# The last expert pair's weights in eight parts per matrix, and six of its eight output sums begun by an identity product

**Trace summary.** One profiled execution on the slowest core, in us unless ns is written; L12 is line 12 of the kernel. 1 busy time (PEld: TensorE's weight loads), 2 busy tenths in 40 slices (PEclk: granted clock), 3 DMA queues, 4 the chain that ended last, 5 costly groups with the idle time before them and its releaser, 6 DMA issues.

```text
span 788.1 us, 9116 instructions
## 1 busy us (share of the span) xinstructions
PE 703.7 (89%) x3786; PEld 382.2 (48%) x3786; DVE 305.3 (39%) x578; ACT 175.8 (22%) x311; POOL 46.6 (6%) x50
## 2 busy tenths in 40 slices
PE   3889999989995399999787999999999998998894
PEld 1568787457784234443333434444443443453442
DVE  3442362375786503333304233333323332322326
ACT  4323353515324011110110102101110110110104
POOL 0006600000000000000000000000000000000000
PEclk9889999999999589999996999999999999999997
DMA  9991331797027849999996899999999999999962
GB/s 333 388 382 53 107 106 66 304 387 303 10 107 300 379 162 429 423 431 397 430 404 261 323 407 430 425 427 424 426 431 425 425 427 427 426 427 426 427 283 106
DMA packets 38857, 261.23 MB, mean 331 GB/s; under 512 B 4002, under 2 KB 4386, under 8 KB 26016
## 3 DMA queue, kind: packets, MB, share of 16 engines
q1 hardware_dynamic: 34560, 250.64, 77.5%
q0 software_dynamic: 2480, 6.16, 2.0%
q10 hardware_dynamic: 1776, 3.84, 1.3%
HBM read 260.76 MB, written 4.20 MB: 336 GB/s over the span
## 4 chain that ended last, share of the span: by engine, by line
PE 73%; DMA 17%; DVE 6%; ACT 2%; issue 1%; DVEq 0%; SPq 0%; POOLq 0%
PE bank L854 24%; PE bank L585 18%; DMA ring<-in_w 12%; PE bank L863 12%; PE bank L871 3%; PE bank L872 2%; DMA x_rows<-mid 2%; PE bank L537 2%; PE bank L828 2%; PE bank L843 1%; DVE x L1593 1%; DMA xg_rows<-x_rows,keep 1%; DMA after<-in_b_mod 1%; PE bank L846 1%; PE bank L711 1%
## 5 line engine op out<-in xcount | busy, mean ns | idle before, releaser
L854 PE MATMUL bank<-ring,low 128*64 128x512 f32 x1024 | 230.7, 604 | 14.0 <-DMA ring<-in_w 11.3
L854 PEld LDWEIGHTS bank<-ring,low 128*64 128x64 f32 x1024 | 77.8, 139 | 157.0 <-issue 157.0
L1593 DVE TENSOR_TENSOR x<-x,bank 128x512 f32<-128x512 f32 x136 | 84.4, 681 | 84.8 <-PE bank L872 83.0
L863 PE MATMUL bank<-ring,low 128*64 128x512 f32 x512 | 113.4, 595 | 1.0 <-DVE x L1593 0.9
L863 PEld LDWEIGHTS bank<-ring,low 128*64 128x64 f32 x512 | 36.2, 137 | 66.1 <-issue 64.5
L1583 DVE SCALAR_TENSOR_TENSOR y_raw<-bank,keep,g2b 128x512 f32<-128x512 f32 x32 | 24.0, 751 | 88.5 <-PE bank L863 88.5
L1643 DVE TENSOR_TENSOR low<-low,bank 128x512 f32<-128x512 f32 x16 | 11.0, 688 | 115.4 <-PE bank L854 115.4
L871 PE MATMUL bank<-y_hi,slot_tok 128*128 128x512 f32 x128 | 53.7, 420 | 0.2 <-DVE y_lo L1588 0.2
L872 PE MATMUL bank<-y_lo,slot_tok 128*128 128x512 f32 x128 | 50.5, 394 | 0.0
L1255 ACT COPY low<-bank 128x512 f32<-128x512 f32 x16 | 9.4, 586 | 177.2 <-PE bank L836 177.2
L585 PE MATMUL bank<-h_hi,w_hi 128*128 128x512 f32 x96 | 40.3, 419 | 6.2 <-DVE w_lo L1331 3.3
(11 more groups left out here) (246 smaller groups left out, 809.3 us busy)
## 6 DMA issues: line engine op xcount, KB each, us to landing
ring<-in_w SPq DMA_DIRECT2D x99, 2048.0 KB, 21.4
ring<-in_w_mod SPq DMA_DIRECT2D x12, 2048.0 KB, 14.9
ring<-in_w_in SPq DMA_DIRECT2D x4, 2048.0 KB, 17.7
ring<-in_w_out SPq DMA_DIRECT2D x2, 2048.0 KB, 12.8
x<-in_x SPq DMA_DIRECT2D x4, 512.0 KB, 6.0
after<-in_b_mod POOLq DMA_DIRECT2D x1, 2048.0 KB, 7.7
x_rows<-mid ACTq DMA_DIRECT2D x4, 512.0 KB, 11.4
out<-x SPq DMA_DIRECT2D x4, 512.0 KB, 2.6
```

The lines of the kernel that those rows point to most:

```text
L854: last = mm(bk[e * CAP:(e + 1) * CAP, :], xb[:, k, e * CAP:(e + 1) * CAP], unit(n % SLOTS, KD)[:, k, :], start=k == 0, stop=k == KD - 1)
L863: last = mm(bk[e * CAP:(e + 1) * CAP, :], hid_t[:, k, e * CAP:(e + 1) * CAP], unit(n % SLOTS, KF)[:, k, hf * 512:(hf + 1) * 512], start=k ...
L1593: return v.tensor_tensor(acc[:, t, c], acc[:, t, c], bk[:, :], ALU.add)
```

**Old kernel.**

- median of the runs: 788.41 us
- the profiled execution's own time: 789.94 us
- its span, first to last instruction: 788.1 us
- PE / DVE / ACT busy, share of the span: 89% / 39% / 22%
- chain that ended last, by engine: PE 73%, DMA 17%, DVE 6%, ACT 2%
- mean granted TensorE clock: 0.95

**Task.**

```python
hid = silu(xb @ w1[e]) * (xb @ w3[e])       # w1, w3: 1024 x 512 for each expert
y   = (hid @ w2[e]) * wt[:, None]           # w2: 512 x 1024
x   = x + g2 * moe                          # moe: the two weighted y of each token
out = x * rsqrt(mean(x * x) + EPS) * final_g
```

**Patch.** For the last pair alone, w1, w3 and w2 are each loaded in 8 DMAs of 512 KB: four parts by the slices k, each for one expert and then the other. PE waits for the parts one by one. Three of the sums of the pair before (groups 4, 5, then 6 and 7) are placed between the four parts of the w3 product. The down product goes by slices k on the outside, so both halves of its columns end together.

Six of the last eight sums begin with a matmul of the identity with `acc`, so that the bank holds the whole sum; three of these products stand ahead of the transposes of the hidden rows, three behind the down product. DVE no longer adds these six groups to `acc`; it adds groups 5 and 7. ACT squares each half for itself, the six out of PSUM, and adds the two halves' sums through the bias of an Identity and of the root. The final multiply goes by halves, six of them with a source in PSUM. The core of the diff (constants, semaphores and the unchanged lines left out):

```diff
+            def last_units(i):
+                n0 = FIRST[PAIRS - 1] + 2 * i
+                w, kk = ((w1_r, KD), (w3_r, KD), (w2_r, KF))[i]
+                slot_used_up(n0 - SLOTS)
+                slot_used_up(n0 + 1 - SLOTS)
+                for j in range(PARTS):
+                    k = slice(j * kk // PARTS, (j + 1) * kk // PARTS)
+                    for e in range(2):
+                        sp.dma_start(unit((n0 + e) % SLOTS, kk)[:, k, :], w[:, 2 * PAIRS - 2 + e, k, :]).then_inc(last_landed[i][j], 16)
...
-            for n in range(SLOTS, len(UNITS)):
+            def last_units(i):
+                n0 = FIRST[PAIRS - 1] + 2 * i
+                w, kk = ((w1_r, KD), (w3_r, KD), (w2_r, KF))[i]
+                slot_used_up(n0 - SLOTS)
+                slot_used_up(n0 + 1 - SLOTS)
+                for j in range(PARTS):
+                    k = slice(j * kk // PARTS, (j + 1) * kk // PARTS)
+                    for e in range(2):
+                        sp.dma_start(unit((n0 + e) % SLOTS, kk)[:, k, :], w[:, 2 * PAIRS - 2 + e, k, :]).then_inc(last_landed[i][j], 16)
+            for n in range(SLOTS, FIRST[PAIRS - 1]):
...
+            for i in range(3):
+                last_units(i)
...
+            FINAL_BANKS = (CA, G0, G1, A1, A3, TB, Y1, Y0)
...
+            def last_pair():
+                p = PAIRS - 1
+                n0 = FIRST[p]
+                xb = xg[:, p % 2]
+                def up_part(i, j):
+                    pe.wait_ge(last_landed[i][j], 32)
+                    n = KD // PARTS
+                    return up_product(n0, xb, i, range(j * n, (j + 1) * n))
+                def combine(g):
+                    if g >= 4:
+                        pe.wait_ge(acc_done, 8 * p - 8 + (g - 3))
+                    combine_group(g, (p - 1) % BUFS, y_hi, y_lo, SUM_BANKS[g % 4]).then_inc(c_done, 1)
+                def sum_so_far(i):
+                    g = HALVES_FIRST[i]
+                    mm(FINAL_BANKS[i][:, :], ident, acc[:, g // 2, (g % 2) * 512:(g % 2 + 1) * 512], start=True, stop=False)
+                pe.wait_ge(xg_ready, 2 * p + 2)
+                pe.wait_ge(w_ready, p + 1)
+                pe.wait_ge(sil_ready, p)
+                for j in range(PARTS):
+                    last = up_part(0, j)
+                last.then_inc(a_done, 1)
+                pe.wait_ge(yl_ready, 2 * p)
+                pe.wait_ge(pt_ready, p + 1)
+                pe.wait_ge(hidt_ready, p)
+                for g in range(4):
+                    combine(g)
+                pe.wait_ge(hid_ready, p)
+                for j in range(PARTS):
+                    last = up_part(1, j)
+                    if j < PARTS - 1:
+                        for g in ((4,), (5,), (6, 7))[j]:
+                            combine(g)
+                last.then_inc(a_done, 1)
+                pe.wait_ge(acc_done, 8 * p)
+                for i in range(3):
+                    sum_so_far(i)
+                pe.wait_ge(hid_ready, p + 1)
+                turn_hid().then_inc(t_done, 1)
+                pe.wait_ge(hidt_ready, p + 1)
+                for k in range(KF):
+                    pe.wait_ge(last_landed[2][k], 32)
+                    for hf in range(2):
+                        for e in range(2):
+                            r = slice(e * CAP, (e + 1) * CAP)
+                            last = mm((Y0, Y1)[hf][r, :], hid_t[:, k, r], unit((n0 + 4 + e) % SLOTS, KF)[:, k, hf * 512:(hf + 1) * 512],
+                                      start=k == 0, stop=k == KF - 1)
+                        if k == KF - 1:
+                            last.then_inc(y_done, 1)
+                pe.wait_ge(sil_ready, p + 1)
+                for i in range(3, 6):
+                    sum_so_far(i)
+                for i, g in enumerate(HALVES_FIRST):
+                    if i % 4 == 0:
+                        pe.wait_ge(yl_ready, 2 * p + 1 + i // 4)
+                    t, c = g // 2, slice((g % 2) * 512, (g % 2 + 1) * 512)
+                    s_ = slot_tok[:, p % BUFS, t * P:(t + 1) * P]
+                    mm(FINAL_BANKS[i][:, :], s_, y_hi[:, c], start=i >= 6, stop=False)
+                    mm(FINAL_BANKS[i][:, :], s_, y_lo[:, c], start=False, stop=True).then_inc(c_done, 1)
...
+            def square(i):
+                g = HALVES_FIRST[i]
+                t, hf = g // 2, g % 2
+                c = slice(hf * 512, (hf + 1) * 512)
+                act.wait_ge(c_done, 8 * (PAIRS - 1) + i + 1)
+                if i >= 6:
+                    act.wait_ge(fin_added, i - 5)
+                src = FINAL_BANKS[i][:, :] if i < 6 else acc[:, t, c]
+                a(h2[:, t, c], src, ACT.Square, accum_out=half_ssq[:, t, hf:hf + 1]).then_inc(fin_ssq, 1)
             for t in range(NT):
-                act.wait_ge(acc_done, 8 * (PAIRS - 1) + HALVES_FIRST.index(2 * t + 1) + 1)
-                a(h2[:, t, :], acc[:, t, :], ACT.Square, accum_out=ssq[:, t:t + 1]).then_inc(fin_ssq, 1)
-                act.wait_ge(fin_ssq, t + 1)
-                a(rstd[:, t:t + 1], ssq[:, t:t + 1], ACT.Sqrt, bias=col["eps"], scale=1.0 / D).then_inc(fin_std, 1)
+                square(t)
+            act.wait_ge(fin_ssq, NT)
+            a(half_ssq[:, :, 0], half_ssq[:, :, 0], ACT.Identity, bias=col["eps"], scale=1.0 / D).then_inc(fin_sum, 1)
+            act.wait_ge(fin_sum, 1)
+            for t in range(NT):
+                square(NT + t)
+                act.wait_ge(fin_ssq, NT + t + 1)
+                a(rstd[:, t:t + 1], half_ssq[:, t, 1:2], ACT.Sqrt, bias=half_ssq[:, t, 0:1], scale=1.0 / D).then_inc(fin_std, 1)
...
+            def last_pair():
+                p = PAIRS - 1
+                add_up(p, range(8))
+                dve.wait_ge(a_done, 2 * p + 2)
+                dve.wait_ge(sil_ready, p + 1)
+                v.tensor_tensor(hid, sil, A3[:, :], ALU.mult).then_inc(hid_ready, 1)
+                for hf in range(2):
+                    dve.wait_ge(y_done, 2 * p + 1 + hf)
+                    weighted(y_raw, p % BUFS, hf).then_inc(yf_ready, 1)
+                for hf in range(2):
+                    dve.wait_ge(yh_ready, 2 * p + 1 + hf)
+                    low_part(y_lo, y_raw, y_hi, hf).then_inc(yl_ready, 1)
+            for p in range(PAIRS - 1):
                 pair(p)
                 if p == XPAIR:
                     further_rounds(dve, extra_round)
-            for i, g in enumerate(HALVES_FIRST):
+            last_pair()
+            FINAL_BANKS = (CA, G0, G1, A1, A3, TB, Y1, Y0)
+            def last_add(i):
                 dve.wait_ge(c_done, 8 * (PAIRS - 1) + i + 1)
-                add_group(g, EXTRA_BANKS[i]).then_inc(acc_done, 1)
+                add_group(HALVES_FIRST[i], FINAL_BANKS[i]).then_inc(fin_added, 1)
             dve.wait_ge(tail_in, 16)
             for t in range(NT):
+                if t < 2:
+                    last_add(6 + t)
                 dve.wait_ge(fin_std, t + 1)
                 v.reciprocal(rstd[:, t:t + 1], rstd[:, t:t + 1]).then_inc(fin_rec, 1)
                 dve.wait_ge(fin_rec, t + 1)
-                v.scalar_tensor_tensor(acc[:, t, :], acc[:, t, :], rstd[:, t:t + 1], tail_fg,
-                                       ALU.mult, ALU.mult).then_inc(fin, 1)
+                for hf in range(2):
+                    i = HALVES_FIRST.index(2 * t + hf)
+                    c = slice(hf * 512, (hf + 1) * 512)
+                    src = FINAL_BANKS[i][:, :] if i < 6 else acc[:, t, c]
+                    ins = v.scalar_tensor_tensor(acc[:, t, c], src, rstd[:, t:t + 1], tail_fg[:, c], ALU.mult, ALU.mult)
+                ins.then_inc(fin, 1)
```

More of the change, by code:

```diff
@@ L62 @@
 BUFS = 4
+PARTS = 4
 SC = dict(c=(0, 8), bmod=(8, 24), pscale=(24, 28), bgk=(28, 32), ng=(32, 33), eps=(33, 34))
@@ L265, in build @@
         rank_pair = take(NT * 2).rearrange("p (t e) -> p t e", t=NT)
+        half_ssq = rank_pair
         decay = take(4 * NCH).rearrange("p (a c) -> p a c", a=4)
@@ L360, in build @@
             "extra_transposed extra_hidt extra_down extra_yf extra_yh extra_yl extra_combined extra_end lists_chain")
-        fin_table, tail_in, fin_ssq, fin_std, fin_rec, fin, stored = sems(
-            "fin_table tail_in fin_ssq fin_std fin_rec fin stored")
+        fin_table, tail_in, fin_ssq, fin_std, fin_rec, fin, stored, fin_sum, fin_added = sems(
+            "fin_table tail_in fin_ssq fin_std fin_rec fin stored fin_summed fin_added")
+        last_landed = [[sem(f"last_landed{i}_{j}") for j in range(PARTS)] for i in range(3)]
         block = ctx.enter_context(nc.Block())
@@ L847, in slots_to_partitions, with up_product @@
                 return last
-            def up_product(n0, xb, w):
+            def up_product(n0, xb, w, ks=range(KD)):
                 bk = (A1, A3)[w]
-                for k in range(KD):
+                for k in ks:
                     for e in range(2):
@@ L1007, in _ @@
             pe.wait_ge(listed, 1)
-            for p in range(PAIRS):
+            for p in range(PAIRS - 1):
                 pair(p)
```

(7 more changed lines are left out.)

**Estimate beforehand.** Pairs wait for weights until the last pair, where PE's path and then DVE's multiplies bind. Terms: 0 up to D plus 1.6 us behind it, added to the 788.41 median, gives 790.0 us; range 787.6 to 792.6.

**Effect.** The edit hardly moved the run time (+0.32%).

The changed kernel took 792.54 us (median of 20 runs) against 789.62 us for the kernel before (median of 20): the ratio is 1.0032 with a 95% interval of 1.0020 to 1.0044, so 1.6 to 3.5 us slower. The forecast was 1.6 us slower in a range of about -0.8 to +4.2. In absolute times it was 790.0 us in a range of 787.6 to 792.6, so the measured time lies just inside the upper end. Part of that is the kernel before: its median was 788.41 us in the three runs known at the forecast and is 789.62 in 20.

A forecast was written before the change was run, and what follows sets the result against it.

The forecast's parts named there:

- D: Start of the last down product; 765.42 us before, forecast 765.3, the same within 0.1.
- The loads: Last pair's 24 small loads: rate between 388 and 427 GB/s, no loss taken; 2.9 us more at 388, covered.
- w2's slack: Last down product: w2's last part expected near 764, wanted at 770.6, so 6.6 us to spare.
- The start of w1's product: Last pair on PE: starts at 743.1 us, 7.02 behind the start of the previous pair's down product.
- R: Start of the down product of the pair before the last, 736.11 us before; the point times are counted from.
- the sums between w3's parts: Inside the last w3 product: 7.02 plus 1.96 for four sums plus 0.2 us for restarts, ending at 761.3.
- more waits on PE: Rival: some twelve new semaphore waits among PE's parts and sums cost 0.2 us each, D 2.4 later, 792.4; 13%.
- The identity products: Three on PE ahead of the transposes, 0.87 us each, 2.6 on the path; DVE's multiply hides only the first.
- cheap: Rival: identity products step 0.23 us, three take 0.7 and hide under DVE's multiply; D 1.8 earlier, end 787.9; 10%.
- The first square: ACT behind the last down product: starts at D + 10.35 instead of D + 12.33, 2.0 us won.
- The half squares: ACT at the end: eight halves at 0.72 us each, putting the first reciprocal at D + 14.7 instead of D + 13.95.
- DVE's tile: Final multiplies: DVE sets the pace, two halves at a 0.64 step plus 0.19, 1.47 us a tile.

The follow-up runs named there:

- head: The change without identity products, ends as before, and four sums moved from between w3's parts to behind w3's product and the transposes; ratio 0.9945 against the kernel before.
- best: head plus identity products only where PE is idle, four DVE adds, root table loaded early, tile order 0, 2, 3, 1; 784.71 us, ratio 0.9928.
- head_whole: head with the last pair's loads whole, as before the change; ratio 0.9988 against the kernel before.

**Why the prediction was right, point by point.**

**Right in sign and size.** The sum was 0 up to D and 1.6 behind it. The trace shows 0.51 and 1.38, together 1.89; the runs 2.5 (1.6 to 3.5). Some of the closeness is luck: the 0.5 that was missing up to D and the 0.2 too much behind it partly cancel, and in absolute time the result is only 0.06 us inside the range. Each of the two halves of the argument has its run: without the first identity products 1.6 us go, with whole loads 2.9 come.

**The loads** were hidden, as forecast. The rate fell to 410 GB/s, between the bounds 388 and 427, where I took no loss; the later end of the stream lies inside w2's slack. The Trainium skill's page "DMA: Bandwidth & Descriptors" asks for at least 1 MiB for each DMA (section "Bandwidth") and fits 2.0 us plus the bytes at 436 GB/s to a DMA issued from GpSimd (section "Anatomy of one DMA"). Taken over to these 24 loads, which SP issues, that would be 41 us on the path, an estimate. The trace gives 4% less rate and no wait.

**The start of w1's product**: R + 6.88, forecast R + 7.0.

**The mis-sized term: the sums between w3's parts.** I took 0.2 us for restarts, from the first sum's 0.50 against 0.40. They cost 0.93, 0.31 for each visit of sums. It is 0.32 into the product where a step is 0.23 (752.43 to 752.75), each part's two slices take 1.86 instead of a quarter of 7.02, and it is 0.34 into the second matmul of a sum instead of 0.23. I had priced one of these three. The w3 product ended at R + 25.83, forecast R + 25.2. It moved D by the 0.5. Of the rival "more waits on PE", 2.4 us, this is the part that came true: the cost lies at the changes of kind, not at the waits as such, since the w1 product, with as many waits for parts, starts and ends without loss (743.71 to 750.71), and the wait ahead of group 7, which follows another sum, costs none (760.01 to 760.24, a step of 0.23).

**The identity products** took 2.68 ahead of the transposes, forecast 2.6; the row of the same form at another place in the kernel priced them. The rival "cheap" is out.

**The first square** came at D + 10.41, forecast 10.35. **The half squares** step 0.57 where I had 0.72: ACT starts the next while it still reads out the accumulator (777.65 against 777.55 + 0.19), so the reciprocal stands at D + 14.24 instead of 14.7. **DVE's tile** took 1.51, forecast 1.47, and the add of group 7 stood between the tiles as forecast. The end is D + 20.99, forecast 21.2: two small errors that partly cancel. A multiply out of PSUM took 0.75 and one from SBUF 0.74, so the larger cost of PSUM that the Trainium skill gives ("VectorE: DVE Perf Modes", section "The TRN2 errata") does not show here.

**What was not seen.** I said that what the removed waits give the four sums take back, and left it there. The run head shows that it need not be so: behind the product they hide under DVE's multiply and ACT's copy, and D is 3.8 us earlier than before.

**What to carry to other kernels.**

A load that arrives earlier is worth what the engine's next unhidden work lets through. Here the parts are worth some 3 us (2.9 in the change, 3.3 in head); the change gave back more than that, 4.8 us, in work that it put on the path, and head kept it by placing the sums beside waits for other engines and not between the parts. Moving adds from DVE to PE as float32 identity products did not pay on the path, where 0.87 us replace 0.60. An engine relieved of its adds can end up idle first and be the bound later. That such products pay in PE's idle time is likely from best, but not shown by itself. To find a change of 2 us in 790, count from an event that both kernels share, not from the span's start.

**What the runs showed of the hardware.**

In one execution of head_whole the granted clock fell after PE had waited 1.97 us for w1. By stretch, with the columns as above:

```profile
746.00:748.00 2.00, 0.78 (x4) 0.40 (x6) 0.73 (x2) 0.62 (x1) 0.00 (x0) 1.00 1.06 451
748.00:750.00 2.00, 2.00 (x8) 0.79 (x6) 0.00 (x0) 0.00 (x0) 0.00 (x0) 0.53 0.96 410
750.00:752.00 2.00, 2.00 (x9) 0.64 (x7) 0.00 (x0) 0.00 (x0) 0.00 (x0) 0.62 1.02 434
752.00:754.00 2.00, 2.00 (x12) 0.81 (x10) 0.00 (x0) 0.00 (x0) 0.00 (x0) 1.00 1.00 426
```

For some 3.5 us it stood near the lower of its two levels (1.2 instead of 2.4 GHz), and the product took 8.78 instead of 7.09 us, 1.7 more. With the same wait (1.98 and 1.97 us) two other executions kept the full clock, as did the kernel before (1.92). The same ten traces hold 50 shorter waits for a load, of 1.0 to 1.6 us, ahead of up products of earlier pairs, and the clock fell behind none of them. So a wait of nearly 2 us cost a fall in one of four executions; how often it does, and whether the parts gain by removing it, these runs do not settle.

The casts of y after the early load of the root's table in best took 0.62 us each as before, with no further table load.
